# A mixture-of-experts decoder layer in float32: experts' rows scattered to a table ordered by choice and token, final stage with plain block loads

**Profile.** One profiled execution on the slowest core, in us unless ns is written; L12 is line 12 of the kernel. 1 busy time (PEld: TensorE's weight loads), 2 busy tenths in 40 slices (PEclk: granted clock), 3 DMA queues, 4 the chain that ended last, 5 costly groups with the idle time before them and its releaser, 6 DMA issues. The chain is left out here.

```text
span 3105.0 us, 41130 instructions
## 1 busy us (share of the span) xinstructions
PE 2792.4 (90%) x14110; PEld 1913.3 (62%) x14111; DVE 1688.7 (54%) x3394; ACT 1104.3 (36%) x2274; POOL 1028.0 (33%) x982
## 2 busy tenths in 40 slices
PE   8989999999976799999999899999899999579980
PEld 4668888888864465665545566666444455456760
DVE  6675556655547566666666578887222222422227
ACT  0012222222235355555555456666211122123322
POOL 1266777866613402112130201100222333011116
PEclk9999999999987699999999999999999999689995
DMA  3333234232353101110020111100864244365848
GB/s 130 132 130 109 102 109 165 101 109 102 109 183 147 36 8 59 37 65 11 30 77 20 48 55 42 42 1 1 333 192 115 93 156 137 124 237 203 351 164 316
DMA packets 150215, 355.30 MB, mean 114 GB/s; under 512 B 13840, under 2 KB 61584, under 8 KB 143888
## 3 DMA queue, kind: packets, MB, share of 16 engines
q1 hardware_dynamic: 129776, 278.47, 25.8%
q0 software_dynamic: 13824, 50.34, 4.8%
q10 hardware_dynamic: 6432, 24.12, 2.0%
HBM read 230.52 MB, written 122.36 MB: 114 GB/s over the span
## 5 line engine op out<-in xcount | busy, mean ns | idle before, releaser
L566 ACT ACTIVATE p_kept<-p_a 128x256 f32<-128x256 f32 x336 | 129.0, 384 | 463.6 <-PE p_a L512 463.5
L1536 DVE CUSTOM_DVE_ANT_0 b_prob_s<-b_pq,b_sel 128x640 f32<-128x640 f32 (+5 forms) x192 | 168.6, 911 | 129.8 <-PE b_pq L1428 123.1
L1464 PE MATMUL b_po<-b_probT,vsw 128*64 128x256 f32 (+1 forms) x1824 | 231.7, 372 | 0.0
L1389 POOL TENSOR_TENSOR b_rate<-gates,b_total 128x256 f32<-128x256 f32 x64 | 37.9, 614 | 578.5 <-DVE b_total L1550 578.5
L1831 DVE CUSTOM_DVE_ANT_0 d_prob<-d_pq,d_bias 128x1024 f32<-128x1024 f32 (+6 forms) x192 | 168.1, 910 | 68.6 <-PE d_pq L1723 66.4
L1488 ACT ACTIVATE b_prob_s<-b_prob_s,b_neg 128x1152 f32<-128x1152 f32 (+15 forms) x128 | 152.8, 1196 | 128.2 <-DVE b_neg L1544 128.0
L1428 PE MATMUL b_pq<-ks,b_q 64*128 64x512 f32 (+3 forms) x688 | 165.1, 543 | 17.0 <-DVE b_seg_max L1536 8.6
L1559 DVE COPY b_probT<-b_pt 128x512 f32<-128x512 f32 (+1 forms) x253 | 152.5, 630 | 46.3 <-PE b_pt L1451 46.0
L1723 PE MATMUL d_pq<-d_keys,d_q 64*128 64x512 f32 (+3 forms) x576 | 165.8, 561 | 4.9 <-DVE d_seg_max L1831 3.9
L1451 PE MATMUL b_pt<-ident,b_prob_s 128*128 128x128 f32 x1088 | 158.2, 282 | 7.5 <-DVE b_probT L1559 7.1
L1464 PEld LDWEIGHTS b_po<-b_probT,vsw 128*64 128x64 f32 x1824 | 107.3, 136 | 92.1 <-issue 54.3
(11 more groups left out here) (379 smaller groups left out, 6069.8 us busy)
## 6 DMA issues: line engine op xcount, KB each, us to landing
projT<-p_result SPq DMA_DIRECT2D x64, 512.0 KB, 2.8
y<-e_y ACTq DMA_DIRECT2D x43, 512.0 KB, 4.4
p_w<-in_wt SPq DMA_DIRECT2D x16, 1024.0 KB, 7.1
p_w_more<-in_wt SPq DMA_DIRECT2D x16, 1024.0 KB, 6.2
gates_T<-projT SPq DMA_DIRECT2D x64, 256.0 KB, 4.3
wgu<-in_w_gu SPq DMA_DIRECT2D x4, 4096.0 KB, 14.8
y<-b_q POOLq DMA_DIRECT2D x20, 512.0 KB, 21.2
p_xin<-in_x SPq DMA_DIRECT2D x16, 512.0 KB, 3.9
```

What stands on the lines that cost most here:

```text
L1464: mm = nc.tensor.matmul(po[u % 2][g * HD:(g + 1) * HD, o:o + w], s.vsw[:, kb, v0 + g * HD:v0 + (g + 1) * HD], probT[:, f % 4, g * w:(g + 1 ...
L1536: nc.vector.tensor_tensor_reduce(out=to, in0=pq[g][:, 0:nb * P], in1=away, scale=slopes[PAIRS * g + i], scalar=-3e38, op0=ALU.add, op1=ALU ...
```

**Timings so far.**

- time, median of 3 runs: 3111.36 us (3105.08 to 3112.23)
- profiled execution: 3106.81 us, span 3105.0 us
- PE busy: 2792.4 us, 90%
- DVE busy: 1688.7 us, 54%
- POOL busy: 1028.0 us, 33%
- software_dynamic DMA queue (the indirect ones and GpSimd's own): 50.34 MB, 4.8%
- zeroing of y: 20 issues of 512 KB: GpSimd from 2201.03, for 10.79 us
- first turning of x in `experts`: 2729.42 us
- last copy of y, store behind it issued: 3018.92 us
- first gather of `finish`: 3022.61 us
- first addition of `finish`: 3029.43 us
- end of the last normalisation: about 3102 us

**Computes.**

```python
def hier_moe(x, wg, bg, we, be, w_gate, w_up, w_down):
    ...
    g_idx = jnp.argmax(g_logits, axis=-1)
    g_w = jnp.take_along_axis(g_prob, g_idx[:, None], axis=1)
    ...
    top_v, top_i = lax.top_k(e_logits, MOE_TOPK)          # 2 of 4
    top_w = jax.nn.softmax(top_v, axis=-1) * g_w
    combine = ...                                         # (tokens, 16), two entries in a row
    h = jax.nn.silu(jnp.einsum('nd,edf->nef', xf, w_gate)) * jnp.einsum('nd,edf->nef', xf, w_up)
    y = jnp.einsum('nef,efd->nd', h * combine[:, :, None], w_down)
    return y.reshape(B, T, D)

def reference(...):
        ...
        h = h + hier_moe(rms_norm(h, norm2_g[l]), ...)
    return rms_norm(h, final_norm_g)
```

**Modification.** The table `y` is now ordered by choice and token: row t + 2048 k takes choice k of token t (the one-hot table holds that number plus one, and zero for padding); rows from 4096 on are spare and take the padding's output. GpSimd writes each y tile with an indirect scatter by the rows of the tile, in place of ScalarE's plain store, and waits for the copies of y itself. Two scatters of a zeroed buffer to spare rows come first, so that the waits count alike. Nothing is zeroed in `merge_branches`. `finish` loads two plain blocks a tile on SyncE, which also stores the result; the first four tiles' blocks are loaded ahead, and from t = 1 on block t+3 is asked for ahead of the wait for tile t.

```diff
--- before.py
+++ after.py
@@ -1976,10 +1976,9 @@
     with ExitStack() as ctx:
         stage = ctx.enter_context(nc.sbuf_tensor("m_stage", [P, OUT_RING, 512], fp32))
         part = ctx.enter_context(nc.sbuf_tensor("m_part", [P, 2, 2, 512], fp32))
-        zeros = s.b_q[0][:].rearrange("p i c -> p (i c)")
         ps = [[ctx.enter_context(nc.psum_tensor(f"m_ps{b}{k}", [P, 512], fp32)) for k in range(2)] for b in range(2)]
-        zeroed, y_cleared, sig_ready, y_ready, gated, summed = (nc.alloc_semaphore("m_" + n) for n in (
-            "zeroed", "y_cleared", "sig_ready", "y_ready", "gated", "summed"))
+        sig_ready, y_ready, gated, summed = (nc.alloc_semaphore("m_" + n) for n in (
+            "sig_ready", "y_ready", "gated", "summed"))
         stored = [nc.alloc_semaphore(f"m_stored{b}") for b in range(OUT_RING)]
         block = ctx.enter_context(nc.Block())
 
@@ -2051,17 +2050,11 @@
 
         @block.gpsimd
         def _(pool):
-            nc.gpsimd.memset(zeros, 0.0).then_inc(zeroed, 1)
-            pool.wait_ge(zeroed, 1)
-            y_t = d["y"].rearrange("(n p) c -> n p c", p=P)
-            for n in range(2 * NT, MAXT):
-                nc.gpsimd.dma_start(y_t[n], zeros).then_inc(y_cleared, 16)
             for n in range(NS):
                 pool.wait_ge(gated, n + 1)
                 if n >= OUT_RING:
                     pool.wait_ge(stored[n % OUT_RING], 16 * (n // OUT_RING))
                 nc.gpsimd.tensor_tensor(stage[:, n % OUT_RING, :], part[:, n % 2, 0, :], part[:, n % 2, 1, :], ALU.add).then_inc(summed, 1)
-            pool.wait_ge(y_cleared, 16 * (MAXT - 2 * NT))
 
 
 def project_and_route(nc, d, s):
@@ -2368,7 +2361,7 @@
             return ctx.enter_context(nc.sbuf_tensor("r_" + name, shape, fp32))
 
         ones = sb("ones", [P, P])
-        constants = [sb(n, [P, k]) for n, k in zip(ROUTE_CONST, (P, NT, NT, P, MAXT + 1, MAXT + 1))]
+        constants = [sb(n, [P, k]) for n, k in zip(ROUTE_CONST, (P, 2 * NT, NT, P, MAXT + 1, MAXT + 1))]
         before, tokens, steps_of, lane, doubles, numbers = constants
         best, exps, total = sb("best", [P, NT, 1]), sb("exps", [P, NT, NG]), sb("total", [P, NT, 1])
         eq, taken, group = sb("eq", [P, NT, NG]), sb("taken", [P, NT, 1]), sb("group", [P, NT, NG])
@@ -2389,6 +2382,7 @@
         lo_hot = sb("lo_hot", [P, NT, 2, P])
         put = sb("put", [P, NT, 2, 2, MAXT])
         weight = sb("weight", [P, NT, 2])
+        second_row, spare, empty = (sb(n, [P, MAXT]) for n in ("second_row", "spare", "empty"))
         pc = ctx.enter_context(nc.psum_tensor("r_pc", [P, NT, NX], fp32))
         pn = ctx.enter_context(nc.psum_tensor("r_pn", [P, NT, NX], fp32))
         pm = ctx.enter_context(nc.psum_tensor("r_pm", [P, 2, MAXT], fp32))
@@ -2544,12 +2538,19 @@
                 nc.vector.tensor_tensor(put[:, ts, :, 1].rearrange("p t k n -> p (t k) n"), hot,
                                         weight[:, ts].rearrange("p t k -> p (t k)").unsqueeze(2).to_broadcast([P, 8, MAXT]), ALU.mult)
                 nc.vector.tensor_tensor(put[:, ts, :, 0], tile_hot[:, ts],
-                                        tokens[:, ts].unsqueeze(2).unsqueeze(3).to_broadcast([P, 4, 2, MAXT]), ALU.mult).then_inc(hot_ready, 1)
+                                        tokens[:].rearrange("p (t k) -> p t k", k=2)[:, ts].unsqueeze(3).to_broadcast([P, 4, 2, MAXT]), ALU.mult).then_inc(hot_ready, 1)
             dve.wait_ge(table_ready, 1)
-            nc.vector.tensor_copy(s.index[:], pm[:, 0, :]).then_inc(index_copied, 1)
+            link(nc.vector.tensor_scalar(second_row[:], pm[:, 0, :], T + 0.5, -float(T), ALU.is_gt, ALU.mult))
+            link(nc.vector.scalar_tensor_tensor(out=second_row[:], in0=second_row[:], scalar=-1.0, in1=pm[:, 0, :], op0=ALU.add, op1=ALU.add))
+            nc.vector.tensor_scalar(s.index[:], second_row[:], 0.0, None, ALU.max).then_inc(index_copied, 1)
             nc.vector.tensor_copy(s.weight[:], pm[:, 1, :])
-            link(nc.vector.tensor_scalar(slot[:], slot[:], float(P), None, ALU.add))
-            link(nc.vector.tensor_copy(s.slot[:], slot[:]))
+            link(nc.vector.tensor_scalar(empty[:], pm[:, 0, :], 0.0, None, ALU.is_equal))
+            link(nc.vector.tensor_scalar(spare[:], numbers[:, 0:MAXT], float(P), tokens[:, 0:1], ALU.mult, ALU.add))
+            link(nc.vector.tensor_scalar(spare[:], spare[:], 2.0 * T, None, ALU.add))
+            link(nc.vector.tensor_tensor(empty[:], empty[:], spare[:], ALU.mult))
+            link(nc.vector.scalar_tensor_tensor(out=empty[:], in0=empty[:], scalar=-1.0, in1=pm[:, 0, :], op0=ALU.add, op1=ALU.add))
+            nc.vector.tensor_copy(s.row[:, 1:MAXT + 1], empty[:])
+            nc.vector.tensor_scalar(s.row[:, 0:1], tokens[:, 0:1], 2.0 * T + NSLOT - 1.0, None, ALU.add)
 
             link(nc.vector.tensor_tensor(at_least[:], numbers[:, 0:MAXT].unsqueeze(2).to_broadcast([P, MAXT, NX]),
                                          base_x[:].rearrange("p g e -> p (g e)").unsqueeze(1).to_broadcast([P, MAXT, NX]), ALU.is_ge))
@@ -2590,12 +2591,12 @@
         ph = ctx.enter_context(nc.psum_tensor("e_ph", [P, P], fp32))
         py = [ctx.enter_context(nc.psum_tensor(f"e_py{k}", [P, 512], fp32)) for k in range(2)]
         gathered = s.gathered
-        y_stored = [nc.alloc_semaphore(f"e_y_stored{b}") for b in range(2)]
-        h_in, x_turned, xT_ready, gu_ready, silu_done, hid_ready, hid_turned, hidT_ready, y_ready, y_copied, \
+        to = [sb(f"to{b}", [P, 1], i32) for b in range(2)]
+        spread = [nc.alloc_semaphore(f"e_spread{b}") for b in range(2)]
+        h_in, blank, row_ready, x_turned, xT_ready, gu_ready, silu_done, hid_ready, hid_turned, hidT_ready, y_ready, y_copied, \
             group_done, cleared, step = (nc.alloc_semaphore("e_" + n) for n in (
-                "h_in", "x_turned", "xT_ready", "gu_ready", "silu_done", "hid_ready", "hid_turned", "hidT_ready",
+                "h_in", "blank", "row_ready", "x_turned", "xT_ready", "gu_ready", "silu_done", "hid_ready", "hid_turned", "hidT_ready",
                 "y_ready", "y_copied", "group_done", "cleared", "step"))
-        y_t = d["y"].rearrange("(n p) c -> n p c", p=P)
         block = ctx.enter_context(nc.Block())
 
         @block.sync
@@ -2620,13 +2621,36 @@
         def _(pool):
             ends = register_ends(pool)
 
+            def spread_rows(i, b):
+
+                pool.wait_ge(spread[b], 16 * i + 16)
+                pool.sem_inc(step, 1)
+                nc.gpsimd.tensor_copy(to[b][:], s.row[:, bass.ds(2 * i + b, 1)]).then_inc(row_ready, 1)
+                pool.wait_ge(row_ready, 2 * i + b + 1)
+                pool.sem_inc(step, 1)
+                pool.wait_ge(y_copied, 4 * i + 2 * b + 4)
+                pool.sem_inc(step, 1)
+                nc.gpsimd.indirect_dma_start(d["y"], bass.IndirectOffsetOnAxis(ap=to[b][:], axis=0), y[b][:], None).then_inc(spread[b], 16)
+
+            for b in range(2):
+                nc.gpsimd.memset(y[b][:], 0.0).then_inc(blank, 1)
+                nc.gpsimd.tensor_copy(to[b][:], s.row[:, b * MAXT:b * MAXT + 1]).then_inc(blank, 1)
+                pool.wait_ge(blank, 2 * b + 2)
+                if b == 1:
+                    pool.wait_ge(spread[0], 16)
+                nc.gpsimd.indirect_dma_start(d["y"], bass.IndirectOffsetOnAxis(ap=to[b][:], axis=0), y[b][:], None).then_inc(spread[b], 16)
             with pool.Fori(1, ends[NG] + 1) as i:
                 for b in range(2):
                     pool.wait_ge(x_turned, 2 * i + b - 1)
                     pool.sem_inc(step, 1)
                     fetch(nc, pool, d, s, b, s.index[:, bass.ds(2 * i + b, 1)], 2 * i + b + 1)
+                    spread_rows(i - 1, b)
             pool.wait_ge(gathered[1], 16 * ends[NG] + 16)
             pool.sem_inc(step, 1)
+            spread_rows(ends[NG], 0)
+            for b in range(2):
+                pool.wait_ge(spread[b], 16 * ends[NG] + 32 - 16 * b)
+                pool.sem_inc(step, 1)
 
         @block.tensor
         def _(pe):
@@ -2678,10 +2702,9 @@
 
             def store(i, b):
                 act.wait_ge(y_ready, 2 * i + b + 1)
-                act.wait_ge(y_stored[b], 16 * i + 16)
+                act.sem_inc(step, 1)
+                act.wait_ge(spread[b], 16 * i + 16)
                 nc.scalar.activation(y[b][:, 0:512], py[0][:], ACT.Copy).then_inc(y_copied, 1)
-                act.wait_ge(y_copied, 4 * i + 2 * b + 4)
-                act.dma_start(y_t[2 * i + b], y[b][:]).then_inc(y_stored[b], 16)
 
             copy_x(0)
             with act.Fori(0, ends[NG]) as i:
@@ -2691,17 +2714,11 @@
                     copy_x(2 * i + b + 1)
                     store(i, b)
             store(ends[NG], 0)
-            act.wait_ge(y_stored[0], 16 * ends[NG] + 32)
-            act.sem_inc(step, 1)
-            act.wait_ge(y_stored[1], 16 * ends[NG] + 16)
-            act.sem_inc(step, 1)
 
         @block.vector
         def _(dve):
             ends = register_ends(dve)
```

(34 more changed lines are left out.)

**Predicted.** TensorE was taken to pace the experts' stage (6.16 us a tile), VectorE with its blocks' arrival the final stage. 3111 + 16 + 5 + 2 + 2 made about 3136 us; predicted 3133, range 3104 to 3165.

**After the run.** Slower: a run takes 1.1% more time than it did.

The changed kernel takes 3141.28 us (median of four runs, 3139.26 to 3148.71) against 3110.91 us before in the same comparison: ratio 1.0109, 95% interval 1.009 to 1.0128. It is slower by about 30 us.

What follows compares the result with a forecast made beforehand.

Steps and rivals of the forecast that it cites:

- Undisturbed tiles hold their pace: Experts' stage: turning of x to landing of the gather takes 11.0 of the 12.3 us two tiles allow; no loss.
- Landings stretch while weights and h stream in: Experts' stage: landings come to about 10 us, the period to 8.1 us, some 8 tiles at 2 us each, +16 us.
- The scatters of zeros at the start delay the third gather: Start of the experts' stage: blank scatters on GpSimd delay the third gather, +5 us.
- The last scatter: End of the experts' stage: a last scatter instead of a plain store, +2 us.
- The final stage: Blocks asked for one tile before use: 5.2 us a tile against 4.5, +8 us over 12 tiles, less 6: +2 us.
- The gain of 6 us: Final stage: quicker start with four blocks loaded ahead, 6 us less, set against the +8 us.
- VectorE's pace in that stage: Final stage: about 3.95 us of VectorE work a tile, while the stage runs at about 4.5 us a tile.
- other side: Landings stay near 5 us, experts lose nothing, final stage falls to VectorE's pace, 10 us less: 3101 us; faster 0.14.
- Zeroing the table: Its twenty issues lay beside matmuls and delayed one addition by about 1 us; dropping it counted as nothing.
- the streaming stretches: Experts' stage while weights and 8 MB of h stream in: some 8 tiles, 2 us each, +16 us.

**Why the prediction came out in range, and where its terms missed.**

The change writes the experts' rows by an indirect scatter on GpSimd in place of a plain store on ScalarE's queue, so that the final stage can load plain blocks on SyncE. 3133 us were forecast, between 3104 and 3165, and slower at 0.71; 3141.28 us were measured against 3110.91, 30 us more. The main cause is the order on GpSimd: each gather of a tile's tokens came to stand behind a scatter that waits for a later copy of y, and the first gather of the stage behind two scatters of zeros. TensorE's waits for gathered rows rose from 9.6 to 29.0 us, nearly all of the 20.7 us that the experts' stage grew by. With the scatters one place later in the order and nothing else changed they fell to 18.5 us and the kernel to 3130.27 us. The rest of the loss is the way into the final stage (+8.6 us) and the final stage itself (+5.0).

- **Undisturbed tiles hold their pace.** Forecast: from one turning of x (TensorE's transposing of a tile's gathered rows) to the landing of the next gather but one pass 11.0 of the 12.3 us that two tiles allow. Measured 10.9 (6.57 to its start and a landing of 4.3), and 6.16 us a tile before and after. Right, though two of its parts were off and cancelled: GpSimd needs 2.8 us from the end of the copy of y to the start of the gather, not 2.4, and the landing is 4.3 us, not 4.8.
- **Landings stretch while weights and h stream in, +16 us over 8 tiles.** The mechanism is right; the term is +12.8 us, and in three tiles rather than eight: beside the weights of the third group the wait is 5.17 us (3.67 before), beside the last weights and h 11.97 and 2.28 (2.73 and 0.21). A gather issued there took 11.7 us. Freed from the scatter in front, the same three waits made 8.3 us. That gathers slow beside transfers of another queue fits the Trainium skill, "DMA: Bandwidth & Descriptors", section "Queues, rings and completion order", by which each DMA engine goes round robin over the queues that have work; no run here shows how the engines take turns.
- **The scatters of zeros at the start delay the third gather, +5 us.** The mechanism is right, the term a little small. Measured: a wait of 9.62 us at the third turning against 2.97, +6.7 us. With the third gather moved ahead of the second of these scatters, first to third turning fell from 25.1 to 19.05 us, but the next gather then waited 3.15 us and the kernel took 3148.17 us (one time), no gain; with the rest of the order freed as well this stretch still waits 3.53 and 1.83 us.
- **The last scatter, +2 us: the step that failed.** It is +8.6 us. The forecast priced the scatter's issue and landing, and the landing is indeed 3.3 us; the DMA engines are idle by 3051. It left out that the next stage begins 9.96 us after the end of the last scatter's issue, with over 7 us in which the profile shows no instruction and no transfer. The kernel before with one unused gather put at that place and nothing else changed went from 3.2 to 9.0 us between the last copy and the final stage, 7.3 of them behind the gather's issue; with two, 7.9 us behind the second. So the price belongs to the exit, the leaving of a stage's program, soon after a software DMA (one that GpSimd issues), and one execution with one gather and one with two show no growth with their number beyond 0.6 us. The trace of the kernel before held a hint: the experts' stage itself begins 9.15 us after the issue of the gathers that end the stage ahead of it (loading five registers included), while no other stage boundary there is without an instruction for more than 3.4 us.
- **The final stage, +2 us: the second step that failed.** Measured +5.0 (88.0 against 83.1 us). The loss that was forecast, a block asked for after a normalisation and added two periods later, so 5.2 us a tile against 4.5 and +8 us, is right in its mechanism: 6.7 us on average from the normalisation to the addition (6.5 forecast), 5.15 us a tile against 4.64 from tile 4 on, +5.6 us. The gain of 6 us that was set against it, for four blocks loaded ahead, isn't there: tile 4 is added 21.6 us after the stage begins, 22.3 before, 0.7 us sooner. With the loads one tile earlier and nothing else changed the stage took 70.7 us, and the kernel 3129.45.
- **VectorE's pace in that stage was put at 3.95 us a tile.** With the loads early enough a tile takes 3.62 us, from the first addition to the last. Its four operations sum to 3.87 us by their rows (1225, 1224, 146 and 1274 ns), but start before the one ahead has ended in its record (the small operation starts at 3070.23, while an addition is recorded until 3070.31). So the gain lying in plain loads is 12.4 us against before, not the 10 that the forecast gave as its other side.
- **Zeroing the table counted nothing.** From the last of attention to the first turning of x three executions with the zeroing took 543.2 to 545.7 us and five without it 543.5 to 546.0.

The terms forecast sum to +25 us on 3111; the two profiled executions differ by 34.3 in those stages, and the medians by 30. Too small were the exit (by 6.6), the final stage (by 3) and the start (by 1.7), too large the streaming stretches (by 3). So the time came out within 8 us of the forecast partly because a term that was too large offset others that were too small. With the three orders loosened together (scatters one place later, the third gather ahead of the second scatter of zeros, the final stage's loads one tile earlier) and all scatters kept, the kernel took 3116.09 us, 1.0019 times before: the final stage gives back 13.4 us, and the exit (8.6) and what is left in the experts' stage (7.0, of which 4.9 are waits for gathers) take 15.6 again. Scattering itself costs the experts' stage at most these 7.0 us, of 282.4.

Open stay how much of these 7.0 us is the scatters' traffic, the 4 us by which the median moved less than the profiled stages (the experts' stage alone ranged from 303.1 to 306.5 us in three executions with the same order in its steady part), and what happens inside the exit.

**What to carry to other kernels.**

When a request moves to another engine, write down that engine's order and ask what each later request now waits for; here the slack of an untouched gather went from 5 us to 1.4, which costs nothing until something else stretches its landing. A ring of four buffers gives the lead only if the request for the fourth does not stand behind a wait for a tile still being worked on. Before a software DMA is made the last thing of a stage, look at how long the stages that end with one already take to hand over: here the profile of before had 9.15 us at such a place, and at most 3.4 at the others.

**What the runs showed of the hardware.**

- A block that ends just behind a software DMA hands over late: 7.3 to 7.9 us from the end of the last gather's issue into the final stage, 9.15 us into the experts' stage of the kernel before (the loading of five registers included), 9.96 or 9.97 us from that of a scatter (five kernels), while a stage ending with a store on ScalarE's queue went on 0.9 us after the data were through. With two gathers in place of one it grew by 0.6 us only. Twenty software DMAs more than 200 us ahead of the end of a stage left its handover as it was (2.30 us with them, 2.27 without).
- Indirect scatters of 128 rows of 4 KB land in 3.3 us, gathers of the same size in 4.3 to 4.8 in the experts' stage (medians); those of the final stage of the kernel before took 6.6.
- In the final stage GpSimd was busy for 55.11 us with gathers and for 23.38 with the roots alone, and VectorE's operations took the same 1.22 and 1.27 us either way.
